# Taking the first two chunks of a projection one token tile at a time, and turning their gated product afterwards

## The diff under test

Tile 1 is no longer transposed ahead of the projection. TensorE computes chunk 0 for tile 0, then the first 15 of 24 matmuls of chunk 1 for tile 0, transposes tile 1, finishes chunk 1 for tile 0, and computes both chunks for tile 1. These four products have tokens on partitions (128 tokens x 256 columns, 24 matmuls each). `Sigmoid` and product are done per tile, into `self.x`; two transposes per chunk turn the product back, and a VectorE copy puts it into `gp`. The transposes of chunk 0 come ahead of chunk 2, those of chunk 1 behind it. Chunks 2 to 16 are computed as before. The first product of mixer 7 already goes tile by tile.

```diff
--- before.py
+++ after.py
@@ -1023,8 +1023,6 @@
         def hand_over_pe(s):
 
             turn_pe(s, 0, 0)
-            if s == 10:
-                turn_pe(s, 0, 1)
 
         def hand_over_act(s):
             post_square(s - 1, 0, 0, 0)
@@ -1941,7 +1939,7 @@
                 self.proj.release = self.release
                 total["const"] += 2
                 self.const = total["const"]
-                names = ["pads", "sigmoid", "glu", "pool_tap", "glu_dve", "glu_pool", "conv_first", "dt_exp", "dt_u", "dt_log",
+                names = ["pads", "half_chunk", "sigmoid", "glu_tokens", "glu_turned", "glu", "pool_tap", "glu_dve", "glu_pool", "conv_first", "dt_exp", "dt_u", "dt_log",
                          "a_exp", "a_ready", "cum_ready", "cum_taken", "conv", "x_done", "turned", "xt_ready",
                          "cb", "rowsum", "seg_ready", "decay", "maps", "y_ps", "y_taken", "ln_sum", "ln_centred",
                          "ln_sq", "ln_var", "ln_root", "ln_scaled", "ln_act", "ln_hi", "ln_lo", "sq", "sq_used",
@@ -1950,7 +1948,32 @@
 
             def release(self, e):
 
+                if e < 4:
+                    return self.sem["glu_tokens"], e + 1
                 return (self.sem["glu"], e // 2 + 1) if e < 8 else (proj_taken, self.base + e - 8 + 1)
+
+            def first_pe(self, pe, c, tt, kts):
+
+                g = self.proj.g0 + c
+                tok = slice(tt * P, (tt + 1) * P)
+                await_rest(pe, g)
+                await_u(pe, 10, 0, tt)
+                if c == 1 and tt == 0:
+                    pe.wait_ge(y_taken, 4 * PASSES.index((9, 0)) + 4)
+                for k in kts:
+                    cols = slice(k * CHUNK, (k + 1) * CHUNK)
+                    ins = three(bank[2 * c + tt][:, 0:CHUNK], u[:, 0, 0, k, tok], w_high(g)[:, cols], u[:, 0, 1, k, tok],
+                                w_rest(g)[:, cols], k == 0, k == KT - 1)
+                if kts[-1] == KT - 1:
+                    ins.then_inc(w_used if tt else self.sem["half_chunk"], 1)
+
+            def turn_glu(self, pe, c):
+
+                S = self.sem
+                pe.wait_ge(S["glu_tokens"], 2 * c + 2)
+                for tt in range(2):
+                    ins = pe.transpose(bank[7 - c][:, tt * P:(tt + 1) * P], self.x[:, c, tt * P:(tt + 1) * P], ident[:])
+                ins.then_inc(S["glu_turned"], 1)
 
             def loads(self, sp):
                 sp.dma_start(self.sums[:].rearrange("p a b c -> p (a b c)"), t["od_const"][:, 0:4 * SEQ])\
@@ -2043,8 +2066,19 @@
                     if c > self.FIRST_PAIR:
                         for idx in range(2 * (c - self.FIRST_PAIR) - 2, min(2 * (c - self.FIRST_PAIR), 16)):
                             silu_x(idx)
+                    if c < 2:
+                        for tt in range(2):
+                            if tt:
+                                act.wait_ge(w_used, g0 + c + 1)
+                            else:
+                                act.wait_ge(S["half_chunk"], c + 1)
+                            act.activation(ta[:, c, tt * P:(tt + 1) * P], bank[2 * c + tt][:, P:CHUNK], ACT.Sigmoid)\
+                                .then_inc(S["sigmoid"], 1)
+                        continue
                     act.wait_ge(w_used, g0 + c + 1)
                     if c < 4:
+                        if c == 2:
+                            act.wait_ge(S["glu_tokens"], 4)
                         act.activation(ta[:, c % 2, 0:SEQ], bank[(2 * c + 1) % 4][:, 0:SEQ], ACT.Sigmoid)\
                             .then_inc(S["sigmoid"], 1)
                     elif c == 4:
@@ -2117,12 +2151,21 @@
                 S, g0 = self.sem, self.proj.g0
                 for c in range(17):
                     rests(g0 + c + LEAD)
-                    if c < 4:
+                    if c < 2:
+                        for tt in range(2):
+                            dve.wait_ge(S["sigmoid"], 2 * c + tt + 1)
+                            dve.tensor_tensor(self.x[:, c, tt * P:(tt + 1) * P], bank[2 * c + tt][:, 0:P],
+                                              ta[:, c, tt * P:(tt + 1) * P], ALU.mult).then_inc(S["glu_tokens"], 1)
+                    if 1 <= c < 3:
                         dve.wait_ge(S["pads"], 4)
-                        dve.wait_ge(S["sigmoid"], c + 1)
+                        dve.wait_ge(S["glu_turned"], c)
+                        dve.tensor_copy(self.gp[:, c - 1, CONV_K // 2:CONV_K // 2 + SEQ], bank[8 - c][:, 0:SEQ])\
+                            .then_inc(S["glu"], 1)
+                    if 2 <= c < 4:
+                        dve.wait_ge(S["sigmoid"], c + 3)
                         dve.tensor_tensor(self.gp[:, c, CONV_K // 2:CONV_K // 2 + SEQ], bank[2 * c % 4][:, 0:SEQ],
                                           ta[:, c % 2, 0:SEQ], ALU.mult).then_inc(S["glu"], 1)
-                        if c == 1:
+                        if c == 2:
                             dve.wait_ge(S["glu"], 2)
                     for j in range(sum(self.TAPS_BESIDE[:c]), sum(self.TAPS_BESIDE[:c + 1])):
                         self.dve_tap(dve, j)
@@ -2239,8 +2282,17 @@
 
             def pe(self, pe):
                 S = self.sem
-                for c in range(17):
+                self.first_pe(pe, 0, 0, range(KT))
+                self.first_pe(pe, 1, 0, range(5))
+                turn_pe(10, 0, 1)
+                self.first_pe(pe, 1, 0, range(5, KT))
+                self.first_pe(pe, 0, 1, range(KT))
+                self.first_pe(pe, 1, 1, range(KT))
+                self.turn_glu(pe, 0)
+                for c in range(2, 17):
                     self.proj.pe_chunk(c)
+                    if c == 2:
+                        self.turn_glu(pe, 1)
                 pe.wait_ge(const_landed, 16 * self.const)
                 pe.wait_ge(S["a_ready"], 2)
                 pe.wait_ge(S["conv"], 6 * 6)
```

## The computation

```python
def odd_mixer(h, w_in, dw_w, dw_b, ...):
    proj = h @ w_in                              # 256 x 1024 by 1024 x 4128
    glu_a = proj[..., :512]
    glu_b = proj[..., 512:1024]
    ...                                          # z, xbc, dt_raw
    g = glu_a * jax.nn.sigmoid(glu_b)            # first product of the projection
    g = depthwise_conv(g, dw_w, dw_b, 15, 15)    # 31 taps for each channel
    g = jax.nn.silu(layer_norm(g, ln_g, ln_b))
    ...                                          # conv of 4 taps, ssd_scan both ways, rms_norm -> y
    return jnp.concatenate([g, y], axis=-1) @ w_out
```

## Baseline

| | |
|---|---|
| profiled execution / its span | 3003.75 us / 3001.9 us |
| busy share of the span | PE 94%, DVE 65%, ACT 48%, POOL 6% |
| last matmul of the part ahead of the mixer; transposes of tile 0 | 2553.16 us; 2553.39 us, 1.03 us |
| `u` of tile 0: its last VectorE split | two ops from 2554.66 us, 1.29 us |
| last `post_term` products, which free banks 2 and 3 | two from 2559.15 us, 1.28 us |
| `Sigmoid` of chunks 0, 1, 2, 3 starts | 2576.94, 2582.70, 2588.46, 2594.22 us |
| granted clock 2554 to 2556, 2556 to 2558, 2558 to 2568 us | 1.00, 0.80, 0.50 |
| granted clock through mixer 7's hand-over, 2068 to 2088 us | 1.00 |
| GpSimd busy 2604 to 2640, 2640 to 2680 us | 34.83 us, 38.66 us |
| one product with a tap on GpSimd (L1986), x60 | min 918, median 925, max 3082 ns |
| chain of waits, 2550 to 2760 us, by line | POOL L1986 38.5%, POOL L1989 21.5% |

### One profiled run, no edit

How to read it: one execution, slowest core, us unless ns; L and a number is a source line. 1 busy time by engine, 2 the same in 40 slices (tenths; PEclk the granted TensorE clock), 3 DMA queues, 4 the chain that set the end, 5 groups by cost and what they waited for, 6 DMA issues and landing times.

```text
span 3001.9 us, 36198 instructions
## 1 busy us (share of the span) xinstructions
PE 2835.0 (94%) x14132; PEld 2344.1 (78%) x14132; DVE 1957.8 (65%) x2581; ACT 1450.0 (48%) x2123; POOL 165.5 (6%) x162
## 2 busy tenths in 40 slices
PE   5999989989999999999898999998999999897999
PEld 4887878757888888888786788787788788884787
DVE  7788785677788797765536555554755555695654
ACT  4454453476454454544546544444544444453543
POOL 0000000000000000000130000000000000492000
PEclk9999999999999999999999999999999999898999
DMA  8567664206677687975641355455355555330553
GB/s 321 205 246 268 231 224 154 92 1 230 233 253 258 209 290 261 299 228 178 226 141 57 140 184 208 170 189 181 114 182 184 194 184 196 136 128 1 185 187 127
DMA packets 100552, 562.74 MB, mean 187 GB/s; under 512 B 20256, under 2 KB 20768, under 8 KB 43936
## 3 DMA queue, kind: packets, MB, share of 16 engines
q1 hardware_dynamic: 100384, 560.43, 53.6%
HBM read 559.30 MB, written 1.09 MB: 187 GB/s over the span
## 4 chain that ended last, share of the span: by engine, by line
PE 80%; DVE 6%; ACT 5%; POOL 4%; issue 3%; DMA 2%; SPq 0%; DVEq 0%; POOLq 0%; ACTq 0%
PE banks L359 24%; PE banks L361 24%; PE banks L360 24%; POOL normed L1986 3%; PE banks L835 2%; POOL od_glu L1989 2%; ACT w_high L336 1%; PE banks L658 1%; DVE ada_terms L432 1%; PE banks L1521 1%; PE banks L1256 1%; DVE w_rest L346 1%; DVE ada_terms L390 1%; ACT normed L677 1%; DVE post_term L539 1%
## 5 line engine op out<-in xcount | busy, mean ns | idle before, releaser
L346 DVE TENSOR_TENSOR w_rest<-w_raw,w_high 128x2048 fp32r<-128x2048 f32 x426 | 977.2, 2295 | 536.8 <-ACT w_high L336 536.3
L336 ACT ACTIVATE w_high<-w_raw 128x2048 fp32r<-128x2048 f32 x426 | 811.0, 1907 | 234.2 <-PE banks L361 200.3
L359 PE MATMUL banks<-w_high,u_parts 128*128 128x512 f32 (+1 forms) x2160 | 828.5, 384 | 32.2 <-DVE post_term L539 14.2
L361 PE MATMUL banks<-w_high,u_parts 128*128 128x512 f32 (+1 forms) x2160 | 816.9, 378 | 0.0
L360 PE MATMUL banks<-w_rest,u_parts 128*128 128x512 f32 (+1 forms) x2160 | 815.5, 378 | 0.0
L359 PEld LDWEIGHTS banks<-w_high,u_parts 128*128 128x128 f32 x2160 | 410.4, 190 | 105.9 <-issue 21.6
L361 PEld LDWEIGHTS banks<-w_high,u_parts 128*128 128x128 f32 x2160 | 410.1, 190 | 76.2
L360 PEld LDWEIGHTS banks<-w_rest,u_parts 128*128 128x128 f32 x2160 | 410.8, 190 | 70.9
L359 PE MATMUL banks<-w_high,gated_high 128*128 128x512 f32 x968 | 379.2, 392 | 3.3 <-DVE w_rest L346 3.3
L361 PE MATMUL banks<-w_high,gated_rest 128*128 128x512 f32 x968 | 377.0, 389 | 0.0
L360 PE MATMUL banks<-w_rest,gated_high 128*128 128x512 f32 x968 | 376.8, 389 | 0.0
(11 more groups left out here) (261 smaller groups left out, 2778.7 us busy)
## 6 DMA issues: line engine op xcount, KB each, us to landing
w_raw<-in_w_ffn_in SPq DMA_DIRECT2D x242, 1024.0 KB, 4.9
w_raw<-in_w_ffn_out SPq DMA_DIRECT2D x121, 1024.0 KB, 4.9
ada_tiles<-in_w_ada SPq DMA_DIRECT2D x128, 512.0 KB, 5.1
w_raw<-in_w_mix SPq DMA_DIRECT2D x54, 1024.0 KB, 4.9
w_raw<-in_w_mix_out SPq DMA_DIRECT2D x22, 1024.0 KB, 4.9
ada_first<-in_w_ada SPq DMA_DIRECT2D x7, 1024.0 KB, 16.5
post_gain_row<-post_mod SPq DMA_DIRECT2D x10, 512.0 KB, 5.9
na_bias<-in_na_bias SPq DMA_DIRECT2D x1, 4096.0 KB, 14.2
```

Source lines behind the costliest of these rows:

```text
L336: act.activation(w_high(g)[:, 0:n], raw[:, g % RING, 0:n], ACT.Copy).then_inc(w_hi_ready, 1)
L346: nc.vector.tensor_tensor(w_rest(g)[:, 0:n], raw[:, g % RING, 0:n], w_high(g)[:, 0:n].bitcast(F32), ALU.subtract).then_inc(w_lo_ready, 1)
L359: nc.tensor.matmul(ps, hi_a, hi_b, start=first_, stop=False)
L361: return nc.tensor.matmul(ps, lo_a, hi_b, start=False, stop=last_)
```

## On the chip

About level: a run takes 0.22% less time than it did.

The changed kernel takes 3001.82 us (median of 19 runs, 2992.83 to 3009.4) against 3008.38 us for the kernel before (19 runs, 3003.79 to 3013.54). The ratio is 0.9978 with a 95% interval of 0.9969 to 0.9986, that is 6.6 us less (4.2 to 9.3, by the ratio's ends). It is faster, by 0.22% (0.14 to 0.31%). The profiled execution took 3000.11 us, its span is 2997.2 us.

What follows compares the result with a forecast made beforehand. In the mixer, TensorE's idle, half-clock start and GpSimd's gapless taps were taken to bind. Chunk 2 ending 8.9 us earlier, less about 0.2 us ahead of group 2's product, saves 8.7 us: 2997.0 us, range 2993.5 to 3001.0.

Steps and rivals of the forecast that it cites:

- half of the 96 matmuls would go into idle time: Start of the mixer: 48 of the 96 matmuls of chunks 0 and 1 move into TensorE's 10.4 us of idle time.
- the clock would stay up in the hand-over: Start of the mixer: no gap over 2.5 us, so full clock is kept; if it falls, the saving is some 6 us.
- The first matmul of tile 1: Projection at the mixer's start: comes at 2567.6 instead of 2568.3 us.
- Chunk 2 was to end 8.9 us sooner: TensorE's projection in the mixer: chunk 2 ends at about 2579.5 instead of 2588.4 us.
- The step to GpSimd: From chunk 2 to GpSimd's start: transposes and copy cost about 0.2 us more, so GpSimd begins 8.7 us earlier.
- The taps kept their length: GpSimd's taps in the mixer: length unchanged, with the same VectorE work beside them.
- The feared additional meetings with VectorE's weight parts: GpSimd's taps: ten more held up would cost 22 us, giving about 3019 us; slower had a chance of 0.04.
- TensorE's own work moves ahead as much: Mixer up to head 6: TensorE's work gets earlier by as much as GpSimd's, so GpSimd stays the last.
- the last step: Whole kernel: a saving of 8.7 us, just short of 0.3%, gives 2997.0 us, range 2993.5 to 3001.0.
- the stretch behind the taps: Behind GpSimd's taps to the end: what follows moves as a whole, for a saving of 8.7 us.

## Looking back

### Why the prediction was right in its mechanism and wrong in its time

**The main cause.** The kernel is faster because GpSimd's chain of 62 taps starts sooner. This chain, which starts when the gated product of channel group 2 is written, ends last in this mixer, and the change starts it 7.8 to 8.4 us sooner (27.83 us from the start of the mixer's transposes in both profiles of the changed kernel, 35.63 and 36.19 us in those of the kernel before). TensorE's matmul behind the taps follows 7.9 to 8.7 us sooner (160.61 and 160.83 us against 168.68 and 169.35 us). With the same kernel, but the taps made to begin 5.4 us later and TensorE's work untouched, that matmul came 3.2 to 3.4 us later. With 48 unused matmuls (5.8 us) put behind chunk 3, so that only TensorE was later, it came 1.1 us later, 0.8 us of which a dip of the clock ahead of them had made.

**Two sources.** It was predicted that half of the 96 matmuls would go into idle time, and that the clock would stay up in the hand-over. Both happened in the profiles of the changed kernel. The second was in part luck: it rested on one profile of the earlier mixer (mixer 7), which has the same order, and in three of all seven profiles the clock fell to 0.50 for some 7 us there, in the second profile of the kernel before too. In this mixer the new order kept 1.00 in three of four profiles. The clock's part can be told apart: with nothing moved, but 68 unused matmuls in the idle time of the kernel before, the granted clock stayed at 1.00 and the matmul behind the taps came 2.7 to 3.4 us sooner. What the full change brings beyond that, 5.1 to 5.3 us (165.94 less 160.83 and 160.61), is put down to the moved work. It is a difference and no run of its own, but it is close to the 5.76 us that 48 of these matmuls take at full clock, less the 0.5 us for turning the product back.

**Step by step.** The first matmul of tile 1 was put 14.2 us behind the start (2567.6 less 2553.4) and came at 14.24 us. Chunk 2 was to end 8.9 us sooner; its `Sigmoid` started 8.8 us sooner. The step to GpSimd was a little too cheap: two transposes and a copy ahead of group 2's product were priced at 0.2 us more than before, and took 0.5 us (first tap 1.60 us behind the start of that `Sigmoid`, before 1.12 us). So 8.4 instead of 8.7 us at the first tap. The taps kept their length, 133.0 us from first tap to the matmul behind them against 133.2 us, with 14 of 122 operations held up in both. The feared additional meetings with VectorE's weight parts did not come. That TensorE's own work moves ahead as much was wrong: with chunk 2 it was 8.3 to 8.8 us sooner, but it came to its wait for the taps only 6.2 to 7.0 us sooner (145.8 us behind the start against 151.9 and 152.8 us). In chunk 4, with its matmuls of 32 columns, the granted clock fell to 0.50 for 10.2 us in the changed kernel and for 6.8 us in the kernel before, 1.7 us more lost. As TensorE still waits 15 us there, it cost nothing.

**What failed is the last step, from the saving to a time and a range.** The prediction took 8.7 us off 3005.59 us, the median of three runs, and gave a range for doubts about clock and taps alone. The same kernel before has a median of 3008.38 us in 19 runs, 2.8 us higher, and single runs of it lie from 3003.79 to 3013.54 us. From 3008.38 us the predicted saving leads to 2999.7 us. The measured 3001.82 us lies 0.8 us above the range's end of 3001.0 us and 4.8 us above the forecast of 2997.0 us: 2.8 us of that are the base, 2.1 us the saving, 6.6 instead of 8.7 us. The measured saving, 6.6 us, has an interval of 4.2 to 9.3 us, which holds the 7.9 to 8.7 us of the traces, so the smaller saving may be no more than spread; in a second set of runs of both kernels it was 0.42%, 0.27 to 0.57%. Most of the spread is made outside the mixer: in seven profiles of five kernels, with the same work ahead of it, the mixer began anywhere from 2553.4 to 2565.3 us, the kernel before alone at 2553.4 and at 2558.5 us.

**What stays open.** No run tries why the time ahead of the mixer comes and goes. Of the 5.1 us between the two profiles of the kernel before, 4.3 us arise in three stretches with a lower granted clock (0.97 instead of 1.00 over 50 us in two of them, 0.50 for some 7 us in the third). When the first profile of the kernel before stood at 443 us, the five profiles of altered kernels were already 2.9 to 4.1 us behind it, and the second profile of the kernel before 0.3 us, though the work up to there is the same; whether the altered programs pay something ahead of the mixer is not shown. It matters for the total: from the start of the mixer to the end the changed kernel took 9.9 to 11.0 us less, more than the 4.2 to 9.3 us of the measured saving. Nor is it shown that the stretch behind the taps, which was predicted to move as a whole, owes anything to the change: it took 277.0 and 276.9 us in the changed kernel and 279.2 and 279.0 us before. In the hand-over to the last layer the granted clock was 1.00 in the one and 0.91 in the other (windows of 20 us from its first transposes, changed kernel first):

```profile
2800.70:2820.70 20.00, 17.89 (x84) 1.00 0.15 53
```

```profile
2803.70:2823.70 20.00, 17.58 (x77) 0.91 0.15 53
```

With the 48 unused matmuls behind chunk 3 it was 0.91 as well and the stretch took 278.6 us, though the order of the hand-over was the changed one; with the taps begun later it took 276.9 us. Such a dip comes and goes from profile to profile, and no part of it can be promised.

### What to carry to other kernels

When a busy engine still waits later for a slow side chain, ask what starts that chain: only the time by which its first input is earlier is saved, and the same work saved or added elsewhere vanishes in the wait. Idle time of TensorE ahead of a layer cost twice here, once as itself and once as half-clock work behind it (2.7 to 3.4 us), and half of a product that needs only the first tile could fill it. One profile in which the clock stayed up through some gaps is no promise that it will again. Forecast a difference, and take the width of the range from the spread of the runs as well: a saving of 0.3% is no larger than what the same kernel varies by from run to run.

### What the runs showed of the hardware

A tap's product of 0.93 us on GpSimd took 2.96 us when it met a weight part of VectorE (128x2048, 2.45 us), and one such meeting less made the chain 2.0 to 2.2 us shorter. The tap that began at 2594.96 us ended at 2597.92 us, 0.8 us behind the end of the VectorE operation, so it stood still meanwhile. The Trainium skill says so too ("SBUF — State Buffer", section "Who interferes with whom"): a `tensor_tensor` with both inputs in SBUF contends with GpSimd's reads. This trace agrees, with 14 held-up operations, each beside a weight part.

In the changed order the clock can go either way. With gaps of 1.7, 1.4 and 2.2 us the granted clock stayed at 1.00 in both profiles of the changed kernel and in that of the kernel whose taps began later, and with the same gaps it went to 0.50 for some 3 us in the profile of the kernel with 48 matmuls more behind chunk 3, which cost 0.8 us. In mixer 7, the same code in all seven profiles, it stayed at 1.00 in four and went to 0.50 in three, which cost 1.1 to 1.3 us. The Trainium skill ("TensorE: Matmul & The Clock Gate", section "What's actually happening") has the clock set by how busy the engine has been recently; the runs agree in kind, with 0.50 after the idle 10.4 us of the kernel before and 1.00 with unused matmuls in them.

The clock also fell with no gap ahead of it. In all seven profiles the busy time is 2.00 us of 2.00 from some 16 us behind the start of the mixer's transposes on, and the granted clock still goes from 1.00 to 0.50 among the 48 matmuls of 32 columns (one each 0.11 us, then each 0.21 us). It is back at 1.00 after 6.8 to 10.2 us, among matmuls of 256 columns. So the busy time of a stretch alone does not tell its clock.
